# Gate and up projections of 18 of 22 chunks by seven block products instead of eight, the residual in DRAM meanwhile, and a layer norm in halves

**Profile.** One profiled execution on the slowest core, in us unless ns is written; L12 is line 12 of the kernel. 1 busy time (PEld: TensorE's weight loads), 2 busy tenths in 40 slices (PEclk: granted clock), 3 DMA queues, 4 the chain that ended last, 5 costly groups with the idle time before them and its releaser, 6 DMA issues.

```text
span 2932.7 us, 35502 instructions
## 1 busy us (share of the span) xinstructions
PE 2832.7 (97%) x15130; PEld 2626.5 (90%) x15130; DVE 1023.1 (35%) x1996; ACT 801.4 (27%) x1406; POOL 956.7 (33%) x432
## 2 busy tenths in 40 slices
PE   8999999989899999999999999998899999999998
PEld 7999999878678999999889999997799789999997
DVE  4221111569964121111522111117766461211113
ACT  4211121345443111121321211123344232112211
POOL 3322332359542322232332322233210233223222
PEclk9999999999999999999999999999999999999999
DMA  4121122111012112121121212120001112111221
GB/s 159 65 65 65 51 72 72 58 58 44 29 37 74 63 65 72 44 86 58 58 71 58 73 58 72 44 86 34 33 27 30 65 52 78 65 58 58 72 66 50
DMA packets 49261, 179.39 MB, mean 61 GB/s; under 512 B 5456, under 2 KB 5968, under 8 KB 49104
## 3 DMA queue, kind: packets, MB, share of 16 engines
q1 hardware_dynamic: 49104, 177.12, 17.5%
HBM read 173.95 MB, written 3.15 MB: 60 GB/s over the span
## 4 chain that ended last, share of the span: by engine, by line
PE 86%; DVE 10%; ACT 1%; issue 1%; POOL 1%; DMA 0%; POOLq 0%; SPq 0%; ACTq 0%; DVEq 0%
PE ps L754 28%; PE ps L755 28%; PE ps L756 28%; DVE y L1251 1%; PE ps L837 1%; DVE ps L1331 1%; DVE x L1245 1%; DVE y L1236 1%; DVE xn L1300 1%; POOL pacc L743 1%; DVE pair L1277 1%; PE ps L955 0%; PE ps L822 0%; ACT junk L1047 0%; POOL w_lo L720 0%
## 5 line engine op out<-in xcount | busy, mean ns | idle before, releaser
L720 POOL TENSOR_TENSOR w_lo<-w_stage,w_hi 128x1024 fp32r<-128x1024 f32 x311 | 739.9, 2398 | 1722.5 <-ACT w_hi L1008 1722.5
L754 PE MATMUL ps<-xn,w_hi 128*128 128x384 f32 x3072 | 1033.4, 336 | 11.2 <-POOL w_lo L720 5.5
L755 PE MATMUL ps<-xn,w_hi 128*128 128x384 f32 x3072 | 1029.4, 335 | 0.0
L756 PE MATMUL ps<-xn,w_lo 128*128 128x384 f32 x3072 | 1029.2, 335 | 0.0
L754 PEld LDWEIGHTS ps<-xn,w_hi 128*128 128x128 f32 x3072 | 579.0, 188 | 15.9 <-issue 7.8
L755 PEld LDWEIGHTS ps<-xn,w_hi 128*128 128x128 f32 x3072 | 579.2, 189 | 1.7
L756 PEld LDWEIGHTS ps<-xn,w_lo 128*128 128x128 f32 x3072 | 579.1, 188 | 0.0
L1021 ACT ACTIVATE act_out<-ps 128x384 f32<-128x384 f32 x176 | 86.6, 492 | 1516.7 <-PE ps L756 1516.7
L1226 DVE TENSOR_TENSOR ps<-act_out,ps 128x384 f32<-128x384 f32 x176 | 99.0, 562 | 1121.6 <-ACT act_out L1021 1121.6
L754 PE MATMUL ps<-w_hi,hid 128*128 128x512 f32 x1056 | 411.6, 390 | 0.0
L756 PE MATMUL ps<-w_hi,hid 128*128 128x512 f32 x1056 | 411.4, 390 | 0.0
(11 more groups left out here) (154 smaller groups left out, 2252.5 us busy)
## 6 DMA issues: line engine op xcount, KB each, us to landing
w_stage<-weights SPq DMA_DIRECT2D x311, 512.0 KB, 4.5
g_pre<-rows SPq DMA_DIRECT2D x7, 512.0 KB, 5.4
x<-x_in SPq DMA_DIRECT2D x6, 512.0 KB, 8.1
g_post<-rows SPq DMA_DIRECT2D x6, 512.0 KB, 5.6
y_out<-x SPq DMA_DIRECT2D x6, 512.0 KB, 2.6
rope<-rope_in SPq DMA_DIRECT2D x1, 384.0 KB, 14.6
lat_g<-rows SPq DMA_DIRECT2D x1, 192.0 KB, 3.2
vec<-vectors SPq DMA_DIRECT2D x1, 144.0 KB, 14.2
```

Of the source, the lines that this page charges most:

```text
L720: pool.tensor_tensor(w_lo[:, s, :], w_stage[:, s, :], w_hi[:, s, :].bitcast(F32), ALU.subtract).then_inc(w_split, 1)
L754: pe.matmul(out, a[0], m[0], start=start, stop=False)
L755: pe.matmul(out, a[0], m[1], start=False, stop=False)
L756: return pe.matmul(out, a[1], m[0], start=False, stop=stop)
```

**Starting point.**

| what | us |
|---|---|
| median of 3 runs | 2936.3 (2934.64 to 2939.14) |
| the profiled execution's own time | 2934.49 |
| its span (first to last instruction) | 2932.7 |
| PE busy | 2832.7 |
| DVE busy | 1023.1 |
| POOL busy | 956.7 |
| ACT busy | 801.4 |

**Task.**

```python
D_MODEL, D_FF = 1024, 2816
def swiglu(x, w_gate, w_up, w_down):
    return (silu(x @ w_gate) * (x @ w_up)) @ w_down
def encoder_layer(x, ffn1, ...):
    x = x + 0.5 * rms_norm(swiglu(rms_norm(x, pre1), wg1, wu1, wd1), post1)
    x = x + rms_norm(mixer_fn(rms_norm(x, mix_pre_g), *mixer_params), mix_post_g)
    x = x + 0.5 * rms_norm(swiglu(rms_norm(x, pre2), wg2, wu2, wd2), post2)
conv_module: pointwise + GLU, depthwise 31 taps, silu(layer_norm(h)), pointwise
```

**Patch.** The first 4 chunks of a feed-forward stay as they were, and form the first block. The other 18 go in pairs, and the blocks are now 4, 2, 4, 4, 4 and 4. A pair is 256 hidden columns. The product of 768 x 1024 inputs (A, in 2 x 2 blocks: token half x half of k) with 1024 x 256 weights (B, 2 x 2 blocks: half of k x chunk) is made of seven block products, with the scheme of Strassen and Winograd: once for gate (g = 0), once for up (g = 1). A product is 4 tiles of k, 3 passes, 12 matmuls of 384 columns into one bank; three banks serve gate and three up. I call the seven products of one g a set.

- Input sums: S1 to S4 are made once per sublayer, in 16 steps (`SUM_STEPS`) of 128 x 1536 elements on DVE, four of them followed by a copy on ACT. The first 8 stand two by two behind the plain chunks of the second token half, the other 8 behind the first 8 down tiles of the first block. S1 lies in spare SBUF, S2 and S3 in the place of `x`, S4 in the place of block A21 in `xn`.
- Residual: since S2 and S3 lie in `x`, ACT issues DMAs that write `x` to DRAM during `opening` (not for the first sublayer, whose `x` is the input), and others that read it back behind product 3 of the last set.
- Weight sums: only B is loaded, as two units per set; POOL makes T1 to T4 in four instructions of 128 x 512 (`sums`), into two more slots. Then the four units are split (the last is 512 wide). The ring is used as two groups of four slots in turn.
- Results: of the outputs three are sums of several products. ACT copies product 0 to SBUF, DVE adds (7 instructions per set of gate; for up 7, four gate products and four subtractions), ACT takes four SiLU per gate set and four rounded copies per up set.
- Down: tiles now go column half by column half, but for the last block. A down unit holds one column half of two chunks, so that half of the slots come free before the other.
- Layer norm: SiLU, copy, subtraction and the transposition before them go in halves of 512 features, with a semaphore step for each half; a down tile of the first row block waits for the first half only.

```diff
-FFN_BLOCKS = ((0, 3), (3, 3), (6, 4), (10, 4), (14, 4), (18, 4))
+FFN_BLOCKS = ((0, 4), (4, 2), (6, 4), (10, 4), (14, 4), (18, 4))
+PLAIN = 4
...
+            for c0, n in FFN_BLOCKS:
+                for c in range(c0, c0 + n, 2):
+                    if c < PLAIN:
+                        turn = group([("column", b, c + k, g) for k in range(2) for g in range(2)])
+                    else:
+                        for g in range(2):
+                            SUM_NO[len(SLOT)] = len(SUM_NO)
+                            turn = group([("pair", b, c, g, k) for k in range(4)], 2, (0, 2, 3, 1))
+                turn = group([("row", b, c, h) for h in range(2) for c in range(c0, c0 + n, 2)], 4,
+                             (0, 1, 2, 3) if n == 4 else (2, 3, 0, 1))
...
+PRODUCTS7 = (("A11", "B11"), ("S2", "T2"), ("A12", "B21"), ("S3", "T3"), ("S1", "T1"), ("A22", "T4"), ("S4", "B22"))
+PAIR_UNIT = {"B11": (0, 0), "B21": (0, 1), "T3": (1, 0), "B22": (1, 1), "T1": (2, 0), "T2": (2, 1), "T4": (3, 0)}
+PAIR_BANKS = ((0, 1, 2), (3, 6, 7))
+PAIR_OUT = ((2, 2, 0, 1), (4, 5, 1, 0), (5, 6, 0, 0), (6, 7, 1, 1))
+SUM_STEPS = [(1, "h"), (1, "l"), (1, "s"), (3, "h"), (3, "l"), (3, "s"), (1, "p"), (2, "h"),
+             (2, "l"), (2, "s"), (3, "p"), (2, "p"), (4, "h"), (4, "l"), (4, "s"), (4, "p")]
+SUMS_READY = {i: SUM_STEPS.index((i, "p")) + 1 for i in range(1, 5)}
...
+                need = range(u, u + 4) if kind == "sums" else (() if u < first + 4 else (u,))
+                if any(before(i) is not None and (before(i) not in self.free_at or self.clock < self.free_at[before(i)]
+                                                  + (ahead if LOADED[i] else 0.0)) for i in need):
                     break
-                if u >= RING and self.clock < self.free_at[before(u)] + ahead:
...
+    def products(b, c, g):
+        m, u = len(s.pairs), UNIT["pair", b, c, g, 0]
+        s.pairs[b, c, g] = m
+        for i in range(7):
+            s.weights(until=u + (0, 2, 2, 2, 2, 3, 3)[i])
+            s.add(2.08, "pair", b, c, g, i, m)
+            for k, last in ((0, 2), (2, 4), (3, 5), (1, 6)):
+                if i == last:
+                    s.free(u + k, "pair", 7 * m + i + 1)
+            if (c, g, i) == (CHUNKS - 2, 1, 3):
+                s.add(0, "reload", b)
+            s.weights()
...
+            if len(order) == 8 and i >= 4:
+                for k in range(2):
+                    s.add(0, "block_sum", b, 2 * (i - 4) + k)
...
+                    for h in range(2):
+                        for t in range(TILES):
+                            down(b, n, t, h, TILES * h + t)
+                            if n == 0 and TILES * h + t < 8:
+                                s.add(0, "block_sum", b, 8 + TILES * h + t)
...
+                elif kind == "sums":
+                    u, = at
+                    n, (b1, b2, t12, t4) = 4 * SUM_NO[u], [w_stage[:, SLOT[u + i], :] for i in range(4)]
+                    for i in range(2):
+                        pool.wait_ge(w_loaded[SLOT[u + i]], 16 * LOADS[u + i])
+                        wait_free(pool, u + 2 + i)
+                    pool.tensor_tensor(t12[:, 0:WIDE], b2[:, 0:WIDE], b1[:, 0:WIDE], ALU.subtract).then_inc(w_sum, 1)
+                    pool.wait_ge(w_sum, n + 1)
+                    pool.tensor_tensor(t12[:, WIDE:], b2[:, WIDE:], t12[:, 0:WIDE], ALU.subtract).then_inc(w_sum, 1)
+                    pool.tensor_tensor(b2[:, 0:WIDE], b2[:, WIDE:], b2[:, 0:WIDE], ALU.subtract).then_inc(w_sum, 1)
+                    pool.wait_ge(w_sum, n + 2)
+                    pool.tensor_tensor(t4[:, 0:WIDE], b1[:, WIDE:], t12[:, WIDE:], ALU.subtract).then_inc(w_sum, 1)
...
+            def winograd(b, c, g, i, m):
+                u, (a, w) = UNIT["pair", b, c, g, 0], PRODUCTS7[i]
+                unit_, column = PAIR_UNIT[w]
+                if i == 0:
+                    pe.wait_ge(pair_done if g else gate_done, 4 * (m // 2))
+                pe.wait_ge(w_split, u + (1, 3, 3, 3, 3, 4, 4)[i])
+                if a[0] == "S":
+                    pe.wait_ge(sum_step, 16 * FFNS.index(b) + SUMS_READY[int(a[1])])
+                if i == 3:
+                    pe.wait_ge(pair_first, m + 1)
+                elif i == 5 and g:
+                    pe.wait_ge(pair_done, 4 * (m // 2) + 1)
+                elif i >= 4:
+                    pe.wait_ge(pair_sum, 7 * m + i - 3)
+                for k in range(4):
+                    mm = mm3(ps[:, PAIR_BANKS[g][i % 3], 0:HALF], unit(u + unit_, column * WIDE + k * P, P),
+                             [input_block(a, j, k) for j in range(2)], k == 0, k == 3)
+                mm.then_inc(pair_full, 1)
...
+                        if n == 0:
+                            pe.wait_ge(up_done, work.q[b, PLAIN - 1, t // 3] + 1)
+                        else:
+                            pe.wait_ge(pair_done, 4 * (work.pairs[b, c0 + nc_ - 2, 1] // 2) + (3 if t == 0 else 4))
...
+            def winograd(b, c, g, i, m):
+                no = m // 2
+                if i == 0:
+                    act.wait_ge(pair_full, 7 * m + 1)
+                    if m > 0:
+                        act.wait_ge(pair_sum, 7 * m)
+                    act.activation(first_p[:, :], ps[:, PAIR_BANKS[g][0], 0:HALF], ACT.Copy).then_inc(pair_first, 1)
+                elif i in (2, 4, 5, 6):
+                    o = (2, 4, 5, 6).index(i)
+                    _, n, chunk, half = PAIR_OUT[o]
+                    if g == 0:
+                        act.wait_ge(pair_sum, 7 * m + n)
+                        act.activation(gates[o], gates[o], ACT.Silu).then_inc(gate_done, 1)
+                    else:
+                        act.wait_ge(pair_prod, 4 * no + o + 1)
+                        act.activation(hid[:, 0, hid_chunk(c) + chunk, cols(half)], ps[:, PAIR_BANKS[1][i % 3], 0:HALF],
+                                       ACT.Copy).then_inc(pair_hi, 1)
...
+            def block_sum(b, n):
+                i, part = SUM_STEPS[n]
+                if part == "s":
+                    act.wait_ge(sum_step, 16 * FFNS.index(b) + n + 1)
+                    act.activation(sums[i][:, 0], raw_sums[i][:, 1], ACT.Copy).then_inc(sum_hi, 1)
+            def spill(b, t):
+                act.wait_ge(xn_ready, norm_no(b, t) + 1)
+                act.dma_start(x_kept[toks(t), :], x[:, t, :]).then_inc(spilled, 16)
+            def reload(b):
+                act.wait_ge(pair_full, 7 * work.pairs[b, CHUNKS - 2, 1] + 4)
+                for t in range(TILES):
+                    act.dma_start(x[:, t, :], (x_kept if b > 0 else x_in)[toks(t), :]).then_inc(x_loaded[t], 16)
...
+            def winograd(b, c, g, i, m):
+                no = m // 2
+                def bank(k):
+                    return ps[:, PAIR_BANKS[g][k % 3], 0:HALF]
+                def summed(out, other):
+                    dve.tensor_tensor(out, bank(i), other[:, :], ALU.add).then_inc(pair_sum, 1)
+                def out_of(o):
+                    return bank(PAIR_OUT[o][0]) if g else gates[o]
+                def times_gate(o):
+                    if g:
+                        dve.wait_ge(pair_sum, 7 * m + PAIR_OUT[o][1])
+                        dve.wait_ge(gate_done, 4 * no + o + 1)
+                        dve.tensor_tensor(out_of(o), gates[o], out_of(o), ALU.mult).then_inc(pair_prod, 1)
+                def low(o):
+                    if g:
+                        _, _, chunk, half = PAIR_OUT[o]
+                        at_ = hid_chunk(c) + chunk
+                        dve.wait_ge(pair_hi, 4 * no + o + 1)
+                        dve.tensor_tensor(hid[:, 1, at_, cols(half)], out_of(o), hid[:, 0, at_, cols(half)].bitcast(F32),
+                                          ALU.subtract).then_inc(pair_done, 1)
+                if i == 6:
+                    low(2)
+                if i > 0:
+                    dve.wait_ge(pair_full, 7 * m + i + 1)
+                if i == 1:
+                    dve.wait_ge(pair_first, m + 1)
+                    summed(r_sum[:, :], first_p)
+                elif i == 2:
+                    if g == 0:
+                        dve.wait_ge(pair_prod, 4 * no)
+                    summed(out_of(0), first_p)
+                    times_gate(0)
+                elif i == 3:
+                    dve.wait_ge(pair_sum, 7 * m + 1)
+                    summed(u_sum[:, :], r_sum)
+                    low(0)
+                elif i == 4:
+                    dve.wait_ge(pair_sum, 7 * m + 3)
+                    summed(first_p[:, :], r_sum)
+                    summed(out_of(1), u_sum)
+                    times_gate(1)
+                elif i == 5:
+                    summed(out_of(2), u_sum)
+                    times_gate(2)
+                    low(1)
+                elif i == 6:
+                    dve.wait_ge(pair_sum, 7 * m + 4)
+                    summed(out_of(3), first_p)
+                    times_gate(3)
+                    low(3)
+            def block_sum(b, n):
```

(25 more changed lines are left out.)

296 lines of the change are left out of this document (191 added, 105 removed).

**Outcome.** Faster: a run takes 3.4% less time than it did.

Before: 2935.5 us median (2934.3 to 2939.1, 4 runs beside the changed kernel). After: 2835.7 us (2833.1 to 2838.6, 4 runs). The ratio is 0.966, 95% interval [0.964, 0.968]: 3.4% faster. The forecast was 2831. The profiled execution has a span of 2831.3 us against 2932.7, 101.4 less; the prediction's sum was 2827.4.

The account below looks back on a forecast made before the run. TensorE's own work, busy 97% of the span, was taken as the bound. The sum 2932.7 - 149.8 + 12 + 1 + 3 + 32 - 5.5 + 4 - 2 gave 2827.4 us of span, forecast as 2831 us, range 2794 to 2872.

Parts of the forecast that it names:

- 864 matmuls less, -149.8 us: Feed-forward gate and up: seven products replace eight, removing 864 matmuls of 384 columns at 0.1733 us, 149.8 us.
- Sums queue in block 0, +32: First down tiles: DVE's block sums take turns with POOL's preparation and delay drains, 8.1 us a sublayer, 32 us.
- PE's clock: Rival: each block 0 spends 10 to 20 us at the lower clock, 24 us more, 2855; chance 0.10.
- The rival in which the queue costs little: Block 0: the queue behind the block sums costs 1.5 us a sublayer instead of 8.1, 2805; chance 0.20.
- Block starts and the one-pair blocks, +13: First down tiles wait for the last subtraction, 20 x 0.6 = 12 us; one-pair blocks' last outputs hold DVE, 1 us.
- behind it stand only the copies of products 4 to 6, due 2 us later: ACT's queue in the last set: claimed that only these copies follow the residual's reload, which costs nothing.
- Weight preparations, +3: POOL's sums and splits take 13.7 us within a 14.56 us set; 16 preparations charged 0.2 each, 3 us.
- Seams, -5.5 and +4: Between sublayers: earlier slots move the third chunk's split, -5.5 us; splits among first norms take turns with DVE, +4 us.
- Layer norm, -2: Convolution's first down tiles: the layer norm in halves is ready some 4 us earlier, saving 2 us.
- Residual, 0: The residual's spill to DRAM and reload have slack enough and cost nothing, bounds 0 and 4 x 3 us.

Follow-up runs that it names:

- after: The changed kernel itself, against the kernel before: 2835.7 us, ratio 0.966; timed again later, 2834.0 us, ratio 0.965.
- sums_late: Against the changed kernel, the last eight block-sum steps stand behind down tiles 4 to 11 of block 0 instead of 0 to 7: 2824.9 us.
- pool_plus2: Against the changed kernel, two more POOL instructions of 128x512 per set, into columns that nothing reads: 2865.3 us.
- ln_whole: Against the changed kernel, only the layer norm's halves undone, one transposition wait, activation and POOL instruction per tile: 2835.6 us.
- combined_reload: Changed kernel with block sums off block 0's start, waits inside first down tiles, and the residual's reload issued behind product 6 instead of 3: 2806.5 us.
- combined: Against the changed kernel, block sums moved behind down tiles 5 to 11 and the first three products, first down tiles waiting inside: 2804.0 us.

**Why the prediction was right.**

The forecast of 2831 stood 5 us (0.2%) under the median, and its sum of spans 3.9 under 2831.3. The two large terms had the right mechanism and nearly the right size. That the total came so near is in part luck: the terms missed by +4.0 us (block sums), -2.6 (block starts and preparations) and +2.4 (seams and layer norm), and in the last of these two differences of the clock, +2.7 and -2.1, cancel. By its own steps:

- **864 matmuls less, -149.8 us.** Right: 8352 counted, 0.1733 apart. Seven products and their group starts cost nothing beyond their matmuls.
- **Sums queue in block 0, +32.** Measured +36.2. The mechanism was right: two sums ahead of the first drain, turns with POOL, nothing taken from the PSUM drain. In us from the start of the down tiles, the drains 0 to 4 were to end at 8.3, 11.3, 15.5, 19.7 and 23.9 and ended at 9.7, 12.4, 15.7, 18.4 and 21.8; the last sum was to start at 32.8 and started at 33.3. The first is late because DVE's last gate product waited 2.88 us for ACT (the row at 94.10), which the working left out. Ahead of the SiLU, ACT had the copy of a block sum and then a rounding of 1.04:

```profile
91.25 1.49 ACT L1245 ACTIVATE sum<-raw_sum 128x1536 fp32r<-128x1536 f32 x1 [6.13 <-DVE raw_sum L1541]
```

  The turns cost a little less than worked out. The argument against the rival "PE's clock" failed: PE was to be never idle over 3 us, and was idle for 4.11. The rival was there in its mechanism, for 6 to 14 matmuls a sublayer that came 0.43 apart. In "after" DVE sets the pace behind them and it costs nothing that can be told apart; in sums_late, where 6.1 to 7.3 us stay with gaps of 4.3 to 4.5, it is worth 1.8 to 3.0. The rival in which the queue costs little would have needed 6 us in all.
- **Block starts and the one-pair blocks, +13.** The wait itself was 0.5 to 0.56 at 16 places, as worked out; in the last block 0.80, 1.10, 1.14 and 0.55. The step that failed is that on ACT "behind it stand only the copies of products 4 to 6, due 2 us later": the six issues themselves hold the queue for 2.8 to 3.5 us, and roundings stand behind them too. It cost 1.4 us; the issues put elsewhere in one piece cost 12. With the preparations (3) the prediction had 16 here; 13.4 came.
- **Weight preparations, +3.** About nothing was seen in the sets of "after"; 13.67 us per preparation against 13.7 forecast. The four sums took 0.09 more each than assumed.
- **Seams, -5.5 and +4.** Neither came. The row that answers to the earlier trace rows is

```profile
1426.53 0.45 PE L913 MATMUL ps<-xn,w_hi 128*128 128x384 f32 x1 [1.88 <-POOL w_lo L865]
```

  PE still waits 1.88 us for the split of the third chunk. The slots are free a tile earlier, but the wait did not move; no run took apart why, and the cause stays open. Nor did the splits among the first norms cost 4: from the last down tiles' start to the mixer or feed-forward behind them it is 38.1, 38.0 and 37.5 us, where it was 38.0, 38.0 and 37.4. The sublayer with the convolution grew by 2.3 us in all (315.5 to 317.8), that with attention shrank by 2.3 (359.0 to 356.7). That is TensorE's clock more than the change: the opening of the convolution takes 28.4 us in "after" against 25.7, but 25.7 in pool_plus2 too. Behind a wait of PE of 3.26 us the next ten microseconds of "after" have a granted clock of 0.70, and 24 matmuls of 384 columns there take 6.26 us:

```profile
567.62:577.62 10.00, 8.89 (x40) 0.70 0.01 2
```

  In the kernel before the same wait, of 3.30 us, was followed by 0.92, and the 24 matmuls take 4.25 us:

```profile
593.48:603.48 10.00, 7.40 (x44) 0.92 0.00 0
```

  Attention's opening went the other way (35.8 us in "after" against 37.9).
- **Layer norm, -2.** Measured -1.4, by ln_whole.
- **Residual, 0.** The reload lands in 7.6 us (median) and DVE never waited for it in "after". The term is right; its issues are what cost.

The terms of the seams and the layer norm together: -3.5 forecast, -1.1 measured. Over the whole, -149.8 + 36.0 + 13.4 - 1.1 = -101.5 us, against 101.4 by the spans (36.0 is 36.2 less the 0.04 that each block 0 had before).

**What to carry to other kernels.**

When a change trades PE time for work on other engines, find the instruction that stands ahead of PE's next bank release, and ask what shares SBUF with it at that moment: here two vector instructions ahead of the first drain cost 6 us a sublayer, while the 22 per pair cost nothing inside the sets. Spreading such work one piece per tile, and never ahead of the first drain, was worth 33 us with nothing computed differently. Count a DMA's issue time on its engine's queue as work; issue in pieces that fit the slack of that queue.

**What the runs showed of the hardware.**

- A DVE instruction with both inputs in SBUF waits for a POOL instruction in progress, even a tiny one: 128x2 took 2.31 us beside a POOL instruction of 2.40, where its like take 0.16 (combined_reload). The Trainium skill (SBUF — State Buffer, "SBUF: two separate sides") has the lock held for a whole instruction; these rows agree, and show it for 128x2 too.
- DVE at 1536 columns of two SBUF inputs: 1.75 us alone, up to 4.0 beside POOL; a 512-wide POOL subtraction 1.29 alone and 2.8 beside DVE.
- Behind a wait of 4.1 to 4.3 us of PE, 6 to 14 matmuls of 512 columns came 0.43 us apart instead of 0.227, at a granted clock of 0.50, the lower level (block 0 of "after" and sums_late); with no gap (combined, block 0) none did. Waits of the same length did not always do the same: behind 3.3 us the clock was 0.70 in one kernel and 0.92 in another.
- Six DMA issues of 512 KB on ACT's queue take 2.7 to 4.6 us, two take 0.8 to 1.7.
